# Modulation products on whole 32-bit weights, token rows scaled before they are turned, and two moves in the order of work

### What does this kernel compute?

```python
mod = jax.nn.silu(c) @ w_mod[l] + b_mod[l]
shift, scale, gate = jnp.split(mod[:, None, :], 3, axis=-1)
mod_c = jax.nn.silu(c_ctx) @ w_mod[l] + b_mod[l]
shift_c, scale_c, gate_c = jnp.split(mod_c, 3, axis=-1)
h = _rms(x, norm_gain[l]) * (1.0 + scale) + shift
hc = _rms(ctx, norm_gain[l]) * (1.0 + scale_c) + shift_c
# h and hc then meet every column of w_in: f (forget gate), b, hq, k, v, ...
x = x + gate * y          # y: both branches, merged and projected
```

### What was edited?

The modulation units are no longer split: TensorE multiplies the raw 32-bit unit with the 32-bit conditioning vectors (2 columns). The token tiles are scaled in place, the even ones on ScalarE and the odd ones on VectorE, and turned with the plain identity. A buffer of a modulation unit becomes free when its product is done. The order of turns, products and joins on TensorE is new, with each join between the halves of the next product. The split of the first gate's unit no longer stands behind the modulation's splits. Late in the kernel gate_values() stands ahead of scan_values(0).

```diff
@@ -133,7 +133,7 @@
 PACKED = [n for n, (m, u) in enumerate(UNITS) if m not in GATES]
 SCAN = D // UC
 PLAIN = [n for n, (m, u) in enumerate(UNITS) if m in ("i", "v") or (m, u) in OUT_WHOLE]
-SPLIT = [n for n, (m, u) in enumerate(UNITS) if m in ("f", "b", "k") or (m, u) in OWN]
+SPLIT = [n for n, (m, u) in enumerate(UNITS) if m in ("f", "b", "k") or ((m, u) in OWN and m != "mod")]
 FIRST_TAIL = SPLIT.index(UNITS.index(TAIL[0]))
 
 
@@ -265,8 +265,6 @@
         A0 = top[0]
         AT = place("AT", [P, TILES, HO])
         ATl = place("ATl", [P, TILES, HO], F32R, offset=A0)
-        rms_diag = place("rms_diag", [P, TILES, P], offset=A0)
-        ccs = place("ccs", [P, KB, 2, 2], F32R, offset=A0 + 3072)
         wraw += [place("wraw_more", [P, KB, UC], offset=A0 + 4096), wraw_scan, wraw_tail]
         yH = place("yH", [P, HO], offset=A0)
         yA = place("yA", [P, HO], offset=A0 + 2048)
@@ -315,7 +313,8 @@
         joined, own_free = sem("joined"), sem("own_free")
         dve_chain, act_chain, pool_chain = sem("dve_chain"), sem("act_chain"), sem("pool_chain")
         sig_c, sc_ready, mod_final = sem("sig_c"), sem("sc_ready"), sem("mod_final")
-        ssx_ready, rrx_ready, diag_ready = sem("ssx_ready"), sem("rrx_ready"), sem("diag_ready")
+        ssx_ready, rrx_ready = sem("ssx_ready"), sem("rrx_ready")
+        even_scaled, odd_scaled = sem("even_scaled"), sem("odd_scaled")
         xT_ready, xT_copied, xT_last, h_ready = sem("xT_ready"), sem("xT_copied"), sem("xT_last"), sem("h_ready")
         h_hi, h_lo, own_ready = sem("h_hi"), sem("h_lo"), sem("own_ready")
         lb_ready, om_ready = sem("lb_ready"), sem("om_ready")
@@ -423,6 +422,8 @@
                         lo_wait(sp, SPLIT.index(before))
                     elif before in PLAIN:
                         sp.wait_ge(plain_used, PLAIN.index(before) + 1)
+                    elif UNITS[before] in MOD:
+                        sp.wait_ge(prod_ready, OWN.index(UNITS[before]) + 1)
                     else:
                         sp.wait_ge(gacc_ready, UNITS[before][1] + 1)
                 if RAW[n] >= RING and n >= len(MOD):
@@ -470,19 +471,19 @@
                     last = mm(dst, both(k), split_buffer(m)[:, 1, k, :], start=False, stop=(k == KB - 1))
                 last.then_inc(prod_ready, 1)
 
-            def mod_product(u):
+            def mod_product(u, k0=0, k1=KB):
 
                 o = OWN.index(("mod", u))
-                if o >= 2:
-                    pe.wait_ge(prod_copied, o - 1)
-                m = split_index("mod", u)
-                lo_wait(pe, m)
-                dst = ps[3 + o % 2][0:4, 0:UC]
-                for k in range(KB):
-                    cond = ccs[:, k, :, :].rearrange("p a c -> p (a c)")
-                    mm(dst, cond, split_buffer(m)[:, 0, k, :], start=(k == 0), stop=False)
-                    last = mm(dst, cond, split_buffer(m)[:, 1, k, :], start=False, stop=(k == KB - 1))
-                last.then_inc(prod_ready, 1)
+                n = index("mod", u)
+                if k0 == 0:
+                    raw_wait(pe, n)
+                    if o >= 2:
+                        pe.wait_ge(prod_copied, o - 1)
+                for k in range(k0, k1):
+                    last = mm(ps[3 + o % 2][0:2, 0:UC], cc[:, k, :], wraw[RAW[n]][:, k, :],
+                              start=(k == 0), stop=(k == KB - 1))
+                if k1 == KB:
+                    last.then_inc(prod_ready, 1)
 
             def mod_join(u):
 
@@ -491,7 +492,7 @@
                 pe.wait_ge(prod_copied, o + 1)
                 if pair >= 2:
                     pe.wait_ge(mod_final, pair - 1)
-                rows = slice(0, 4)
+                rows = slice(0, 2)
                 for cb in range(2):
                     j = 2 * (2 * (o % 2) + cb)
                     last = mm(ps[2 if pair % 2 else 7][:, j:j + 2], prod[rows, o % 2, cb * P:(cb + 1) * P],
@@ -606,37 +607,32 @@
 
 
             def x_transposes(t):
-                pe.wait_ge(diag_ready, t // 2 + 1)
+                pe.wait_ge(odd_scaled if t % 2 else even_scaled, t // 2 + 1)
                 if t >= 2:
                     pe.wait_ge(xT_copied, t - 1)
                 b = 5 * (t % 2)
                 for k in range(KB):
-                    last = mm(two(b)[:, k * P:(k + 1) * P], xt[:, t, k * P:(k + 1) * P], rms_diag[:, t, :],
-                              start=True, stop=True)
+                    last = nc.tensor.transpose(two(b)[:, k * P:(k + 1) * P], xt[:, t, k * P:(k + 1) * P], ident)
                 last.then_inc(xT_ready, 1)
 
+            pe.wait_ge(sc_ready, 1)
+            mod_product(MOD[0][1])
             x_transposes(0)
             x_transposes(1)
-            pe.wait_ge(sc_ready, 1)
-            mod_product(MOD[0][1])
+            mod_product(MOD[1][1], 0, 4)
+            mod_join(MOD[0][1])
+            mod_product(MOD[1][1], 4, KB)
             x_transposes(2)
-            mod_join(MOD[0][1])
             x_transposes(3)
-            mod_product(MOD[1][1])
+            mod_product(MOD[2][1], 0, 4)
+            mod_join(MOD[1][1])
+            mod_product(MOD[2][1], 4, KB)
             x_transposes(4)
-            mod_join(MOD[1][1])
             x_transposes(5)
-            mod_product(MOD[2][1])
-            mod_product(MOD[3][1])
-            mod_join(MOD[2][1])
-            mod_join(MOD[3][1])
-            mod_product(MOD[4][1])
-            mod_product(MOD[5][1])
-            mod_join(MOD[4][1])
-            mod_product(MOD[6][1])
-            mod_join(MOD[5][1])
-            mod_product(MOD[7][1])
-            mod_join(MOD[6][1])
+            for o in range(3, len(MOD)):
+                mod_product(MOD[o][1], 0, 4)
+                mod_join(MOD[o - 1][1])
+                mod_product(MOD[o][1], 4, KB)
             first_gate(0)
             mod_join(MOD[7][1])
             for k in range(1, KB):
@@ -811,10 +807,10 @@
                                   ones[:, 0:1], start=True, stop=True)
                 last.then_inc(gv_ready, 1)
 
+            gate_values()
             pe.wait_ge(sum_copied, KB)
             scan_values(0)
             weights_T(HEADS - 1)
-            gate_values()
             scan_values(1)
             pe.wait_ge(wTh_ready, HEADS)
             pe.wait_ge(wTl_ready, HEADS)
@@ -903,7 +899,7 @@
 
             def prod_copy(what, u):
                 o = OWN.index((what, u))
-                rows = slice(0, 4 if what == "mod" else P)
+                rows = slice(0, 2 if what == "mod" else P)
                 act.wait_ge(prod_ready, o + 1)
                 if o >= 2:
                     act.wait_ge(joined, o - 1)
@@ -934,35 +930,32 @@
                 f(htmp[:, k % 4, TL:T], src[:, TL:T], ACT.Identity, scale=modT[:, KB + k, 1:2],
                   bias=modT[:, k, 1:2]).then_inc(h_ready, 1)
 
-            def mod_hi(o):
-                split_hi(split_index(*MOD[o]))
+            def x_scale(i):
+
+                act.wait_ge(rrx_ready, i + 1)
+                f(xt[:, 2 * i, :], xt[:, 2 * i, :], ACT.Copy, scale=rrx[:, 2 * i:2 * i + 1]).then_inc(even_scaled, 1)
 
             squares(0)
-            mod_hi(0)
+            x_scale(0)
             squares(1)
-            mod_hi(1)
             prod_copy(*MOD[0])
+            x_scale(1)
             squares(2)
-            mod_hi(2)
             prod_copy(*MOD[1])
-            mod_hi(3)
+            x_scale(2)
+            prod_copy(*MOD[2])
             xT_copy(4)
             xT_copy(5)
             modulate(0)
-            mod_hi(4)
-            prod_copy(*MOD[2])
             prod_copy(*MOD[3])
-            mod_hi(5)
             modulate(1)
             prod_copy(*MOD[4])
             modulate(2)
-            mod_hi(6)
             modulate(3)
             prod_copy(*MOD[5])
-            mod_hi(7)
-            prod_copy(*MOD[6])
             split_hi(split_index("f", 0))
             modulate(4)
+            prod_copy(*MOD[6])
             modulate(5)
             prod_copy(*MOD[7])
             modulate(6)
@@ -1247,9 +1240,7 @@
             lbs = c["lb"].rearrange("p (d l h) -> p d l h", d=2, l=2)
             v.tensor_tensor(lbd[:], lbs[:, :, 1, :], lbs[:, :, 0, :], ALU.subtract).then_inc(lb_ready, 1)
             dve.wait_ge(sig_c, 1)
-            link(v.tensor_tensor(cc, cc, modT[:, 0:KB, :], ALU.mult))
-            link(v.tensor_copy(ccs[:, :, 0, :], cc))
-            v.tensor_tensor(ccs[:, :, 1, :], cc, ccs[:, :, 0, :].bitcast(F32), ALU.subtract).then_inc(sc_ready, 1)
+            v.tensor_tensor(cc, cc, modT[:, 0:KB, :], ALU.mult).then_inc(sc_ready, 1)
 
             def weighted(dst, w, k):
 
@@ -1276,44 +1267,32 @@
                 v.tensor_tensor(hT[:, k, 1, :], htmp[:, k % 4, :], hT[:, k, 0, :].bitcast(F32),
                                 ALU.subtract).then_inc(h_lo, 1)
 
-            def x_diag(i):
+            def x_scale(i):
 
                 dve.wait_ge(rrx_ready, i + 1)
-                for t in (2 * i, 2 * i + 1):
```

(25 more changed lines are left out.)

### What does the profiler show before the change?

How to read it: one execution, slowest core, us unless ns; L and a number is a source line. 1 busy time by engine, 2 the same in 40 slices (tenths; PEclk the granted TensorE clock), 3 DMA queues, 4 the chain that set the end, 5 groups by cost and what they waited for, 6 DMA issues and landing times.

```text
span 506.8 us, 8825 instructions; the slowest of 8 cores (500.8 to 506.8 us)
## 1 busy us (share of the span) xinstructions
PE 473.3 (93%) x3218; PEld 424.7 (84%) x3218; DVE 316.3 (62%) x487; ACT 237.4 (47%) x342; POOL 70.0 (14%) x80
## 2 busy tenths in 40 slices
PE   0996789899999999999999999999999999999997
PEld 0973569788998988889999999998777898889997
DVE  1678796757776798867657575666758200257681
ACT  3687555833435463255154545237646500447350
POOL 0100020000000000000447873235000000000000
PEclk9998999889999999999999999999999959999999
DMA  7999357744434534345504050400041388267910
GB/s 233 330 319 241 125 176 238 211 125 131 160 124 134 201 125 161 132 166 182 219 18 167 0 167 2 167 1 2 0 167 32 134 233 304 101 214 239 298 46 22
DMA packets 12745, 76.60 MB, mean 151 GB/s; under 512 B 1376, under 2 KB 1952, under 8 KB 5024
## 3 DMA queue, kind: packets, MB, share of 16 engines
q1 hardware_dynamic: 12704, 76.05, 45.8%
HBM read 75.79 MB, written 0.26 MB: 150 GB/s over the span
## 4 chain that ended last, share of the span: by engine, by line
PE 86%; ACT 4%; DVE 4%; issue 3%; DMA 1%; POOL 1%; ACTq 0%; DVEq 0%; SPq 0%; POOLq 0%
PE PS L454 16%; PE PS L455 15%; PE PS L456 15%; PE PS L469 4%; PE PS L470 4%; PE PS L535 3%; PE PS L614 3%; PE PS L549 3%; PE PS L521 2%; DVE wsplit L1233 2%; PE PS L604 2%; PE PS L728 2%; PE PS L603 2%; ACT wsplit L897 2%; PE PS L800 2%
## 5 line engine op out<-in xcount | busy, mean ns | idle before, releaser
L1233 DVE TENSOR_TENSOR wsplit<-wraw,wsplit 128x2048 fp32r<-128x2048 f32 (+1 forms) x50 | 98.9, 1989 | 38.8 <-ACT wsplit L897 37.2
L897 ACT ACTIVATE wsplit<-wraw 128x2048 fp32r<-128x2048 f32 (+1 forms) x50 | 82.0, 1641 | 11.5 <-DMA wraw<-w_units 11.5
L454 PE MATMUL PS<-hT,wsplit 128*128 128x512 f32 (+1 forms) x192 | 70.9, 369 | 2.4 <-DVE hT L1276 2.1
L455 PE MATMUL PS<-hT,wsplit 128*128 128x512 f32 (+1 forms) x192 | 69.0, 359 | 0.0
L456 PE MATMUL PS<-hT,wsplit 128*128 128x512 f32 (+1 forms) x192 | 69.0, 359 | 0.0
L454 PE MATMUL PS<-wsplit,hT 128*128 128x256 f32 x192 | 55.3, 288 | 0.0
L456 PE MATMUL PS<-wsplit,hT 128*128 128x256 f32 x192 | 54.3, 283 | 0.0
L455 PE MATMUL PS<-wsplit,hT 128*128 128x256 f32 x192 | 54.3, 283 | 0.0
L469 PE MATMUL PS<-wsplit,hown 128*128 128x256 f32 x192 | 47.2, 285 | 1.6 <-POOL hown L1641 1.6
L470 PE MATMUL PS<-wsplit,hown 128*128 128x256 f32 x192 | 46.1, 280 | 0.0
L454 PEld LDWEIGHTS PS<-hT,wsplit 128*128 128x128 f32 x192 | 37.0, 193 | 8.7 <-issue 3.8
(11 more groups left out here) (255 smaller groups left out, 1020.6 us busy)
## 6 DMA issues: line engine op xcount, KB each, us to landing
wraw<-w_units SPq DMA_DIRECT2D x47, 1024.0 KB, 6.5
wraw<-w_f SPq DMA_DIRECT2D x8, 512.0 KB, 4.2
wraw<-w_b SPq DMA_DIRECT2D x8, 512.0 KB, 3.4
xt<-tokens SPq DMA_DIRECT2D x3, 1024.0 KB, 12.5
wraw_more<-w_units SPq DMA_DIRECT2D x3, 1024.0 KB, 10.4
wraw_scan<-w_units SPq DMA_DIRECT2D x3, 1024.0 KB, 10.0
wraw_exp<-w_units SPq DMA_DIRECT2D x3, 1024.0 KB, 9.1
wraw_key<-w_units SPq DMA_DIRECT2D x2, 1024.0 KB, 13.1
```

Source lines behind the costliest of these rows:

```text
L454: mm(dst, xh, yh, start=first, stop=False)
L455: mm(dst, xh, yl, start=False, stop=False)
L897: f(split_buffer(m)[:, 0, :, 0:w], raw_unit(n), ACT.Copy).then_inc(hi_ready, 1)
L1233: v.tensor_tensor(s[:, 1, :, 0:w], raw_unit(n), s[:, 0, :, 0:w].bitcast(F32), ALU.subtract).then_inc(lo_ready, 1)
```

### How long did it take before?

| what | number |
|---|---|
| time, median of 3 runs (lowest to highest) | 508.68 us (508.58 to 509.44) |
| profiled execution: its time | 508.34 us |
| its span on the slowest core (5) | 506.8 us |
| spans of the eight cores | 500.8 to 506.8 us |
| busy PE / DVE / ACT / POOL | 473.3 / 316.3 / 237.4 / 70.0 us |
| TensorE's waits for the diagonal matrices (L614) | 12.9 us, one wait, at the start |
| TensorE's waits for split modulation units (L483) | 5.0 us, two waits |
| TensorE's waits for copied products (L497) | 2.0 us, two waits |
| first 32 instructions of the turns (L614, from 12.90 us) | 6.51 us |
| TensorE's wait for sumH before the scan values (L535) | 0.3 us |
| granted clock 30 to 40, 40 to 50, 50 to 60 us (core 5) | 0.95, 0.84, 0.86 |
| DMA share and rate 20 to 30 us, 40 to 50 us | 1.01, 337 GB/s; 0.96, 241 GB/s |

### What was expected?

TensorE's work in the first 67 us was taken to bound the change: last product near 59.2 us, first hown product 68.5 against 67.3 us, so 1.2 us later. Predicted 509.7 us, range 506.3 to 511.8.

### What happened to the run time?

New time over old: 0.9915, so faster.

| | before | changed |
|---|---|---|
| time, median of 7 runs each | 508.91 us | 505.27 us |
| ratio to before, 95% interval | | 0.9915 (0.9892 to 0.9938) |
| span of the profiled execution, slowest core (5 in both) | 506.8 us | 501.5 us |
| spans of the eight cores | 500.8 to 506.8 us | 491.8 to 501.5 us |
| first product with hown, core 5 | 67.32 us | 62.77 us |

The change makes the kernel 0.85% faster, which is 4.3 us by the ratio and 3.6 us between the medians. The ratios leave out runs in which one die ran at a lower clock than the other, three of the seven here; the other four have a median of 504.83 us.

What follows compares the result with a forecast made beforehand.

Steps and rivals of the forecast that it cites:

- The transposes keep their 2.0 us each: In the first 67 us on TensorE: turning a token tile still takes 2.0 us, as before the change.
- start of the first product: Head of the kernel: the first modulation unit is there at about 12.4 us.
- eight products with the slow start: Modulation products on TensorE: 27.5 us for eight, plus some 2.5 us for the half-speed start.
- six turns: Transposes of the token tiles on TensorE in the first stage: 12.1 us for six.
- seven joins: Joins on TensorE in the first stage, before the last product ends: 3.7 us for seven.
- hand-offs and waits: TensorE's first stage: 1 us allowed for hand-offs up to the end of the last product.
- from there to the first hown product: Behind the last product: copy, join and finish about 1.8 us, then 7.5 us to the hown product.
- products in full 32 bits cost as much as the missing splits give: First stage: eight products take 12.5 us more; removed splits save TensorE 5 us of waits; hown 1.2 us later.
- The rival that the prediction held strongest: First stage: continuous work keeps TensorE's clock up, hand-offs vanish, last product near 56 us, kernel 506.5 us; faster given 0.30.
- the chain behind the last product gets shorter: End of the first stage: copy no longer late behind two modulations; copy, join and finish need about 1.8 us.
- behind the first hown product TensorE passes a shift on to the end: After 67.32 us TensorE is busy nearly without a break, so a shift of that product reaches the end.
- can fill a wait of 0.3 us: Later in the kernel: moving the gate vectors can fill a wait of 0.3 us.

### Why was the prediction wrong?

**The main cause of the measured outcome.** The kernel got faster because turning (transposing) the token tiles now takes one TensorE instruction for a 128x128 block instead of two, in a stage that TensorE's own time alone decides, since the modulation units are multiplied whole in 32 bits and no longer wait to be split. With only the turns put back to a 32-bit matmul with the identity (two instructions a block, called two passes below), the changed kernel took 511.5 us instead of 505.3: 6.2 us, more than the whole gain (7.0 us by the ratios to the kernel before, 1.0053 and 0.9915). The three pairs of tiles, 3.77 us each in place of 1.90, make 5.6 us of that; the rest is not accounted for. The move of the gate vectors works against the gain: alone on the kernel before it cost 2.5 us. In the changed kernel, undoing it gave 1.2 us by the ratios, which is not clear of the noise.

**The step that failed: "The transposes keep their 2.0 us each."** The sum priced nc.tensor.transpose as the 32-bit matmul with a diagonal matrix that it replaced. A plain 32-bit matmul is two instructions, a transpose of 32-bit data one: 96 instructions for six tiles before, 48 after, and a tile took 0.95 us, not 2.0. The trace before could have told it. The transposes of the keys, four for each of the twelve key blocks, stood in its list of instructions as x48, one each, and 48 transposes of hT blocks took 5.25 us in its chain, 0.11 us each where the turns took 0.25 (2.02 us for a tile of eight blocks):

```profile
L673 PE MATMUL PS<-small,kn 128*128 128x128 f32 x48 | 7.2, 272 | 0.0
340.42 5.25 PE PS L728 x48
```

The terms of the sum against core 5 of the changed kernel, the slowest; hown is the copy of the modulated tokens that GpSimd makes, and the first product with it marks the end of the stage:

| term | predicted, us | measured, us |
|---|---|---|
| start of the first product | 12.4 | 11.66 |
| eight products with the slow start | 27.5 + 2.5 | 31.3 (the first 6.25) |
| six turns | 12.1 | 5.7 (three pairs of 1.90) |
| seven joins | 3.7 | 3.7 |
| hand-offs and waits | 1 | 0.5 |
| end of the last product | 59.2 | 52.92 |
| from there to the first hown product | 9.3 | 9.85 |
| first hown product | 68.5 | 62.77 |

The product term is what is left of 52.92 less 11.66 us after the others. The end of the last product was missed by 6.3 us and the turns by 6.4; the other errors cancel.

**What was right.** That products in full 32 bits cost as much as the missing splits give: a kernel with whole units but the turns and gate vectors of before came to its first hown product at 67.92 us (68.4 on the mean of the cores; predicted 68.5) and took 1.0019 times the time before, about 1.0 us more; the sum had 1.2. That it fits so closely is in part luck: the products are 3.54 to 3.64 us each, 3.4 predicted, and a pair of turns was 3.77 us, 4.0 predicted. The rival that the prediction held strongest, that continuous work keeps the clock up and the last product then ends near 56 us, did not carry the time either: in that kernel no core had more than 1.7 us of clock deficit up to 75 us (the deficit is the time lost to the lower level: one less the granted clock, times the length, added up), and the last product ended at 58.05 us. The Trainium skill's page FP8 and Floating Point Precision, TensorE Precision Notes, gives true FP32 four passes through the array; the trace agrees in time: one full matmul of 256 columns takes 0.455 us (1.82 us for four), a single-pass one before took about 0.115 us, four times less. The profile lists two instructions for it and not four, each of twice the single-pass time. Also right was that the chain behind the last product gets shorter, its copy no longer standing behind two modulations: 9.85 us from the end of that product to the first hown product, 12.3 before.

**Half right: behind the first hown product TensorE passes a shift on to the end.** It does, but the clock adds its own. In the kernel before every core ran part of the first 75 us at the lower level (3.4 to 6.9 us of deficit). On core 5 the matmuls slowed down right behind its waits, 1.1 and 1.2 us for a copy and a split, and 3.8 us for a split; start, duration and the wait ahead in brackets:

```profile
39.41 0.37 PE L483 MATMUL PS<-wsplit,ccs 128*4 128x256 f32 x1 [1.22 <-DVE wsplit L1233]
39.79 0.42 PE L483 MATMUL PS<-wsplit,ccs 128*4 128x256 f32 x1
48.97 0.28 PE L483 MATMUL PS<-wsplit,ccs 128*4 128x256 f32 x1 [3.76 <-DVE wsplit L1233]
49.52 0.42 PE L483 MATMUL PS<-wsplit,ccs 128*4 128x256 f32 x1
```

Kept busy, seven of eight cores of the changed kernel lost none; without splits but with two-pass turns no core lost over 1.7 us, and with splits but one-pass turns they lost 1.7 to 8.5. The sum held the slow start, but nothing for these falls nor for the one around 95 us, which four cores had before (3.4 us each) and two after (1.7 and 3.4). The latter is not shown to be the change's doing: in the changed kernel with its gate vectors put back (they run at about 400 us, long behind that point) five of eight cores had 1.7 to 3.5 us there.

**Missed: the gate vectors' move "can fill a wait of 0.3 us".** It does fill it, and costs 2.5 us. The gate vectors are products of one column late in the kernel, the scan values beside them products of 64 columns. On the kernel before, that move alone gave 511.56 us against 509.02 (ratio 1.0049, 1.0030 to 1.0068). The same narrow products in another order fall to 1.2 GHz sooner and stay longer: in four profiles with the old order (32 cores) a core's clock deficit from 385 us on was 0 or 3.4 to 5.2 us, in three with the new one (24 cores) 0 or 6.8 to 8.6 us. Fewer cores fall (12 of 24 against 26 of 32), but the slowest core sets the time, and in each of the seven profiles at least three of the eight fell. With the gate vectors put back in the changed kernel the deficits were 5.2 us at most again; its time, 502.67 us, is 0.9892 of the kernel before against 0.9915, and the intervals overlap.

**Both parts are needed.** Turns in one pass alone gave 0.9958 of the time before, whole units alone 1.0019, both together (gate vectors where they were) 0.9892. Multiplied, the two alone would give 0.9977. The rest, some 4.3 us, is what the turns save and, with the splits in place, lose again to waits and to the lower clock. The first hown product shows the same, on the mean of the cores: 1.8 us sooner with the turns alone, 1.4 us later with whole units alone, 4.5 us sooner with both (62.5 against 67.0 us), so 4.1 us beyond the two added up. Whole units take away the waits that had swallowed the turns' saving, and the turns pay for the time that whole units add.

### What carries over to other kernels?

Before an operation is priced as unchanged because shapes are the same, count the instructions in the profile: a 32-bit matmul with a diagonal or the identity was two, a transpose one, and the profile had an example of each. When one part removes waits by adding engine time and another removes engine time, test them apart and together; here neither was worth half of what both were. On a kernel whose slowest core sets the time, a reordering of small products is to be judged by the granted clock of all cores, and not by the wait it fills.

### What did the runs show of the hardware that I had not expected?

- Products of 64 columns and one column, started without a pause so that TensorE reads as busy for 5.00 of every 5 us, were followed by a fall of the granted clock to 0.50. On the cores that fell, the order alone decided how much was lost: 3.4 to 5.2 us with gate vectors between two groups of scan values, 6.8 to 8.6 us with them ahead of both. A core could also lose nothing, in both orders, with the same instructions. Which cores do was not the same from run to run, and what decides it stays open.
- At the start the first product took 6.25 us, the later ones 3.54 to 3.64, while the windows to 20 us show a granted clock of 1.00. The slow start is seen in the distance between starts and not in that column.
